# A decoder step with product-key experts: the first routed heads one by one, and two more gather buffers

## The chip, the cores and the metric

The kernel runs on one core of one Trainium2 chip. The core has five engines with instruction streams of their own: TensorE (PE, matmuls into PSUM), VectorE (DVE), ScalarE (ACT), GpSimd (POOL) and SyncE (SP, here only DMA issues). They meet through semaphores. The metric is the device time of one launch in microseconds, as the median of three runs. Beside it stands one profiled execution, of which the trace is.

## The reference

One step of a hybrid decoder layer for a prompt of 256 tokens (with 16 meta tokens ahead) and 32 sample tokens (8 sequences of 4), all in float32. What is cut to here:

```
h = rms_norm(x); z = h @ w_in                       # columns: qa ka va qb kb vb gb lr(16) gate_a gate_b
ya = sliding-window attention(qa, ka, va)
yb = gated linear attention(qb, kb, vb, decay(lr @ w_gate_up))      # also updates a state per sample
x += (sigmoid(gate_a) * (ya @ w_a) + sigmoid(gate_b) * (yb @ w_b)) @ w_out
h = rms_norm(x)
q = h @ w_peer_q                                    # 8 heads x 2 halves x 64
s = q . sub_keys                                    # 128 keys for each half
16 best of each half -> 256 sums -> 16 best pairs -> 16 expert numbers, softmax weights
act = gelu(u[expert] . h);  x += sum(weight * act * v[expert])      # rows of 1024 from 16384 experts
y = rms_norm(x)
```

Every token takes 8 heads x 16 experts, and for each expert a row of u and a row of v: 288 tokens x 128 x 8 KB is 302 MB of gathered rows.

## The kernel before, in words

**Tiles.** A and B are 128 prompt rows each, C holds the 32 sample rows (and the meta rows for the mixer). Weights come through a ring of three 2 MB slots and four more slots in memory that is free later. `UNITS` lists the loads in order, each with its slot and with the event that SP waits for before it issues the load. TensorE's results up to the gathers are the jobs of `psum_jobs()`; job n lies in bank n modulo 8 and waits until job n - 8 has been drained by DVE ("v") or ACT ("a").

**The mixer** takes the first 210 us. Projections run eight contraction steps deep (`rows_of`, `cols_of`); a float32 matmul shows as two instructions. `sample_update(m)` computes, for head m of four, the outer products by which the sample state grows, from a block-diagonal value tile `vblk` that GpSimd makes; DVE adds them (`sample_state`).

**Routing.** A unit is 32 gathers of 128 rows: unit 0 is tile C (its 32 rows with 8 heads), units 1 to 4 are tile A with two heads each, 5 to 8 tile B. For each unit DVE runs `route_step` 0 to 13: five steps of best keys, six of best sums, two of expert numbers, the weights with an Exp on ACT in between. TensorE turns the result (`spread_lists`), DVE writes `idx` and `wT`, and only then may GpSimd issue the unit's gathers. Unit 0 is routed alone; the steps of unit n from 2 on run between dots from q = 38 + 16 (n - 2), one step to a dot; those of unit 1 from q = 17 to 27.

**The gather loop** runs over q = 0 to 287 on all engines at once:
- POOL: `gather(q)` fetches 128 rows of 8 KB into a buffer once `combine` has read the buffer's last content. Gathers 0 to 23 use four buffers, later ones eight; some of these lie where `mT` and weights were, so gather 24 also waits for the job `wB3`.
- PE: `spread_rows(k)` puts the rows of h that q needs into PSUM (two 512-column matmuls), for two gathers at a time in tiles A and B (`SHARED`). PSUM has room for two; a spread waits for the dot two spreads before.
- DVE: `dot(q)`, 1024 products summed into one activation input a row.
- ACT: Gelu, weight, and the 32-column matrix `wz`.
- PE: `combine(q)`, four matmuls side by side, adds the weighted v rows to the sums.

Between them stand the jobs of `WORK`, each with the q at which TensorE does it and the q at which it is drained: `za1` to `zb7` (branch projections, 8 instructions each), `wA0` to `wB3` (output projection, 16 each), `hA`, `hB` (transposes of the normed rows), `pq`, `ps` (queries and scores of a unit), `list`. Tile A is normed after dot 15. Tile B is normed on DVE after dot 30, its two casts to the spread's format are on GpSimd after gather 34. The second half of the query weights (`wq1`, ring slot 0) stays until the last unit.

## Time and profile before

| | us |
|---|---|
| median of 3 runs | 1014.48 |
| lowest, highest | 1013.63, 1016.08 |
| profiled execution, whole | 1016.8 |
| its span in the trace | 1014.9 |
| mean granted TensorE clock | 0.715 of full |

The span is 1.9 us shorter than the execution's own time: it begins with the first and ends with the last profiled instruction. Rows name the program line (L585 is line 585), the engine, the operation, the tile written and the tiles read. Brackets at the end of a row give the idle time before it and what ended it.

### The profile page before, as it was taken

The page shows a single profiled execution, that of the slowest core. Times are in us where ns is not written, and L with a number is a line of the kernel's source. Part 1 is how long each engine was busy: PE and PEld are TensorE (multiplying, and loading weights), DVE is VectorE, ACT ScalarE, POOL GpSimd, SP SyncE. Part 2 cuts the span into 40 slices and gives each one's busy share as a digit, 9 for nine tenths or more (in the row PEclk, how much of TensorE's full clock was granted, in tenths as well). Part 3 has the DMA queues.
Part 4 walks back from the last instruction along what each step waited for, and adds up shares of the span by engine and source line. Part 5 has one row for each costly group of instructions (what it writes and reads, how often), then busy time and mean ns, then how long its engine had stood idle before and what let it go on. Part 6 is the DMA issues. An engine that isn't in the chain of part 4 may idle for free.

```text
span 1014.9 us, 13633 instructions
## 1 busy us (share of the span) xinstructions
PE 760.1 (75%) x4549; PEld 385.5 (38%) x4549; DVE 591.7 (58%) x1467; ACT 371.9 (37%) x1148; POOL 302.6 (30%) x322
## 2 busy tenths in 40 slices
PE   6999999998898357677776877576666666666664
PEld 5677776577566132332332432121111111111111
DVE  2122444363545758897998889856455454545453
ACT  2140532141223345448443434434333333333343
POOL 3000000211222344343443343343333333333330
PEclk9999999798999557765866757565555555555555
DMA  9822248606985979999999999999999999999993
GB/s 326 281 107 86 82 127 289 213 21 249 361 323 194 378 298 424 426 427 426 426 427 426 426 428 425 426 427 426 424 428 426 427 426 428 427 426 426 425 426 133
DMA packets 67610, 347.44 MB, mean 342 GB/s; under 512 B 8867, under 2 KB 14086, under 8 KB 30662
## 3 DMA queue, kind: packets, MB, share of 16 engines
...
q8 instruction: 37, 0.61, 0.2%
...
## 4 chain that ended last, share of the span: by engine, by line
DMA 38%; PE 33%; DVE 12%; issue 9%; ACT 6%; POOL 0%; DVEq 0%; SPq 0%; POOLq 0%; ACTq 0%
DMA uv<-in_peer_uv,idx 38%; PE ps L631 11%; PE ps L1010 5%; DVE uv L1817 4%; PE ps L1022 3%; PE ps L956 2%; PE ps L735 2%; ACT wz L1276 1%; ACT acts L1273 1%; PE ps L716 1%; PE ps L623 1%; ACT acts L1269 1%; PE ps L866 1%; PE ps L943 1%; DVE pick L1745 1%
## 5 line engine op out<-in xcount | busy, mean ns | idle before, releaser
L1817 DVE CUSTOM_DVE_ANT_0 uv<-ps,uv 128x1024 f32<-128x1024 f32 x288 | 350.7, 1221 | 197.1 <-DMA uv<-in_peer_uv,idx 185.9
L1010 PE MATMUL ps<-uv,wz 128*32 128x256 f32 x2304 | 280.6, 576 | 227.2 <-ACT wz L1276 226.7
L585 POOL DMA_INDIRECT uv<-in_peer_uv,idx x288 | 274.2, 952 | 491.6 <-PE ps L1010 429.3
L1010 PEld LDWEIGHTS ps<-uv,wz 128*32 128x32 f32 x2304 | 55.1, 132 | 416.7 <-ACT wz L1276 404.2
L1269 ACT ACTIVATE acts<-dots 128x1 f32<-128x1 f32 x288 | 58.2, 202 | 398.8 <-DVE dots L1817 398.5
L631 PE MATMUL ps<-hT,ring 128*128 128x256 f32 (+3 forms) x528 | 131.6, 410 | 0.0
L631 PEld LDWEIGHTS ps<-hT,ring 128*128 128x128 f32 (+1 forms) x528 | 101.1, 194 | 26.6 <-issue 3.9
L1276 ACT ACTIVATE wz<-cst,acts 128x32 f32<-128x32 f32 x288 | 92.5, 321 | 9.4
L1273 ACT ACTIVATE acts<-acts,wT 128x1 f32<-128x1 f32 x288 | 84.8, 295 | 9.4
L987 PE MATMUL ps<-hlb,e 128*128 128x512 f32 x128 | 76.7, 700 | 0.0
L987 PE MATMUL ps<-hla,e 128*128 128x512 f32 x128 | 66.1, 610 | 0.0
L548 POOL TENSOR_TENSOR vblk<-vb,cst 32x1024 f32<-32x1024 f32 x4 | 7.5, 1886 | 157.8 <-PE ps L866 101.4
L987 PEld LDWEIGHTS ps<-hlb,e 128*128 128x128 f32 x128 | 31.6, 307 | 50.6 <-issue 49.8
L987 PEld LDWEIGHTS ps<-hla,e 128*128 128x128 f32 x128 | 27.2, 265 | 40.7 <-issue 28.8
L1817 DVE DVE_READ_ACCUMULATOR2_ANT dots<- 128x1 f32 x288 | 23.9, 83 | 0.0
L956 PEld LDWEIGHTS ps<-hT,ring 128*128 128x128 f32 x128 | 19.5, 245 | 3.2 <-issue 3.2
L956 PE MATMUL ps<-hT,ring 128*128 128x128 f32 x128 | 20.2, 332 | 0.0
L1269 ACT ACT_TABLE_LOAD x14 | 18.0, 1283 | 0.2
L956 PEld LDWEIGHTS ps<-hT,tslot 128*128 128x128 f32 x128 | 15.9, 206 | 2.8 <-issue 2.8
L956 PE MATMUL ps<-hT,tslot 128*128 128x128 f32 x128 | 16.7, 292 | 0.0
L943 PE MATMUL ps<-cst,lists 128*128 128x16 f32 x72 | 12.8, 314 | 4.8 <-DVE lists L1770 4.8
L735 PE MATMUL ps<-ybT,tslot 128*128 128x256 f32 x64 | 15.6, 389 | 0.0
...
## 6 DMA issues: line engine op xcount, KB each, us to landing
ring<-in_w_in SPq DMA_DIRECT2D x8, 2048.0 KB, 8.3
uv<-in_peer_uv,idx POOLq DMA_INDIRECT x288, 15.3
ring<-in_w_out SPq DMA_DIRECT2D x2, 2048.0 KB, 9.9
tslot<-in_w_out SPq DMA_DIRECT2D x2, 2048.0 KB, 19.9
tslot<-in_w_branch_a SPq DMA_DIRECT2D x2, 1024.0 KB, 10.6
tslot<-in_w_branch_b SPq DMA_DIRECT2D x1, 2048.0 KB, 17.5
tslot<-in_w_peer_q SPq DMA_DIRECT2D x1, 2048.0 KB, 8.2
ring<-in_w_peer_q SPq DMA_DIRECT2D x1, 2048.0 KB, 10.4
```

The costliest lines, as they stand in the source:

```text
L585: pool.indirect_dma_start(uv[s][:, :], None, peer_uv, bass.IndirectOffsetOnAxis(ap=idx[:, u, at:at + 1], axis=0)).then_inc(uv_landed[s], 16)
L631: ins = pe.matmul(bank[0:n, 0:width], w[:, k, c0:c0 + n], hT[:, k, 0:width], start=(k == 0), stop=(k == KT - 1))
L735: ins = pe.matmul(out, w[:, j, mt * P:mt * P + P], rows[:, j, 0:AB], start=(j == 0), stop=(j == 3))
L943: ins = pe.matmul(bank[:, 16 * k:16 * k + 16], lists[:, k].rearrange("p i k -> p (i k)"), C_("gcol"), start=True, stop=True)
L956: ins = pe.matmul(bank[:, hh * P:hh * P + P], w[:, k, c0:c0 + P], hT[:, k, COL[t]:COL[t] + P], start=(k == 0), stop=(k == KT - 1))
L987: ins = pe.matmul(ps[:, 2 * (k % 2) + n, :], e8[:, v, :], rows[:, cols], start=True, stop=True)
L1010: ins = pe.matmul(ps[32 * c:32 * c + 32, bank, c0:c0 + 256], wz[q % NS], uv[s][:, D + 256 * c:D + 256 * c + 256], start=opens, stop=True, ...
L1022: ins = pe.matmul(out[:, 0:256], mT[:, k, COL[t]:COL[t] + P], w[:, k, c0:c0 + 256], start=(k == 0), stop=(k == KT - 1))
L1269: act.activation(acts[:, 0, s:s + 1], dots[:, s:s + 1], ACT.Gelu).then_inc(gelu_done, 1)
L1273: act.activation(acts[:, 1, s:s + 1], acts[:, 0, s:s + 1], ACT.Copy, scale=wT[:, u, at:at + 1]).then_inc(factored, 1)
L1276: act.activation(wz[s], C_("slots")[:, 32 * (g % 4):32 * (g % 4) + 32], ACT.Copy, scale=acts[:, 1, s:s + 1]).then_inc(wz_ready, 1)
L1817: dve.tensor_tensor_reduce(u, rows, u, 1.0, 0.0, ALU.mult, ALU.add, dots[:, s:s + 1]).then_inc(dotted, 1)
```

## The change

1. **Two more buffers.** Gathers 0 to 23 go round six buffers (`slot_of`). The new ones, `uv8` and `uv9`, lie in ring slot 0, on top of `wq1`. That unit is loaded a second time, as `wq1b`, once 24 gathers have been combined; heads 4 to 7 read it.
2. **Unit 1 head by head.** `half_step(w, step)` routes one head of unit 1; head 0 in gathers 17 to 22, head 1 in 23 to 28. Each has its own list (`la1`, `lb1`). The gathers of unit 1 take first the 16 of head 0, then those of head 1 (`pick_of`), so that a spread serves one gather and not two.
3. **Tile B later.** Its squares, norm, transposes, casts and low parts move from q = 29 to 53 to q = 55 to 74; `quarter_rows` goes to q = 80 to 87. Jobs `wB1` to `wB3` go from 16, 17, 19 to 17, 19, 21, and six branch jobs shift by one place.
4. **Gate projection `gr6`** is computed ahead of `list0` and not behind it.
5. **The low-rank projection** loses its own matmuls: its 16 columns ride with the key and value projection (272 columns instead of 256), ACT copies them, and three transposes turn them. The load `gb` waits for `kv2` instead of `lrT`.
6. **The sample state** is updated for two heads at a time, each head in its own 64 columns of the array; four DVE additions over 128 partitions take the place of eight over 64. GpSimd makes `vblk` for two heads ahead.
7. The load of `gffn` is issued right behind `wo1b`, because `wq1b` now stands last in the queue.

The diff, cut to its changed lines:

```diff
--- before.py
+++ after.py
@@ -109,8 +109,8 @@
-    jobs += [("hT2.0", "v"), ("hT2.1", "v"), ("kv1", "a"), ("kv2", "a"), ("lrT", "v")]
-    jobs += [(f"qc{j}", "a") for j in range(AG)]
+    jobs += [("hT2.0", "v"), ("hT2.1", "v"), ("kv1", "a"), ("kv2", "a")]
+    jobs += [("qc0", "a"), ("qc1", "a"), ("lrT", "v"), ("qc2", "a"), ("qc3", "a")]
@@ -126,10 +126,9 @@
-             ("us1.1", "v"), ("o1", "v"), ("woC", "v"), ("us2.0", "v"), ("us2.1", "v"), ("sqC", "a"), ("ybT0", "v"),
-             ("us3.0", "v"), ("us3.1", "v"), ("ybT1", "v"), ("hTC", "v"), ("gr0", "a"), ("pqC", "a"), ("pqTC", "a"),
+             ("us1.1", "v"), ("o1", "v"), ("woC", "v"), ("sqC", "a"), ("ybT0", "v"), ("ybT1", "v"), ("hTC", "v"), ("gr0", "a"), ("pqC", "a"), ("pqTC", "a"),
...
-    jobs += [(f"gr{m}", "a") for m in range(2, 6)] + [("list0", "x"), ("gr6", "a"), ("gr7", "a"), ("za0", "v"),
+    jobs += [(f"gr{m}", "a") for m in range(2, 7)] + [("list0", "x"), ("gr7", "a"), ("za0", "v"),
@@ -142,9 +141,9 @@
-UNITS = [("kv", 0, None), ("q", 1, None), ("vb", 2, None), ("gb", 0, "lrT"), ("qkb", 1, "qc3"), ("ga0", 2, "vbT3"),
+UNITS = [("kv", 0, None), ("q", 1, None), ("vb", 2, None), ("gb", 0, "kv2"), ("qkb", 1, "qc3"), ("ga0", 2, "vbT3"),
...
-         ("wo1", 5, "o2"), ("wq0", 6, "o1"), ("wq1", 0, "woC"), ("wo0b", 2, "gr7"), ("wo1b", 3, "za7")]
+         ("wo1", 5, "o2"), ("wq0", 6, "o1"), ("wq1", 0, "woC"), ("wo0b", 2, "gr7"), ("wo1b", 3, "za7"), ("wq1b", 0, "sample gathers")]
@@ -158,7 +157,7 @@
-    return q % 4 if q < WIDER else q % NS
+    return (0, 1, 2, 3, NS, NS + 1)[q % 6] if q < WIDER else q % NS
@@ -169,18 +168,25 @@
-    if TILE_OF[q // GROUPS] == C:
+    if q // GROUPS == 0:
...
+    if q // GROUPS == 1:
+        return i % 16, i // 16
...
-SHARED = [8 if TILE_OF[q // GROUPS] == C else 2 for q in range(NQ)]
+SHARED = [(8, 1)[q // GROUPS] if q < 2 * GROUPS else 2 for q in range(NQ)]
...
-FIRST_ROUTE = {17: (0, 1), 18: (2, 3), 19: (4, 5), 20: (6,), 21: (7,), 22: (8,), 23: (9,), 24: (10,), 25: (11,),
-               26: (12,), 27: (13,)}
+HALF_ROUTE = ((0, 1), (2, 3), (4, 5, 6), (7, 8, 9), (10, 11), (12,))
+FIRST_ROUTE = {17 + 6 * w + i: (w, steps) for w in range(2) for i, steps in enumerate(HALF_ROUTE)}
+def lists_made(n):
+    return n + 1 if n == 0 else n + 2
@@ -193,20 +199,18 @@
-    if n == 1:
-        return FIRST_ROUTE.get(q, ())
...
-MERGE_AT = (-1, -1, 0, 0, 1, 2, 3, 4, 5, 6, 7, 8, 9, 9)
+MERGE_AT = (-1, 0, 0, 1, 1, 2, 3, 4, 5, 6, 7, 8, 9, 9)
...
-         ("ps1", "a", 16, 16, 7), ("wB1", "v", 16, 18, 5), ("wB2", "v", 17, 19, 6), ("wB3", "v", 19, 20, 5),
-         ("list1", "v", 27, 27, 6), 
-("hB0", "a", 31, 31, 5), ("hB1", "a", 32, 32, 5), ("pq2", "a", 33, 34, 5),
+         ("ps1", "a", 16, 16, 7), ("wB1", "v", 17, 18, 5), ("wB2", "v", 19, 20, 6), ("wB3", "v", 21, 22, 5),
+         ("la1", "v", 22, 22, 7), ("lb1", "v", 28, 28, 7), 
+("hB0", "a", 57, 57, 5), ("hB1", "a", 58, 58, 4), ("pq2", "a", 33, 34, 5),
@@ -293,6 +297,8 @@
+        (vblk1,), _ = place(h_at + 4096, ("vblk1", [SAMP, DEC_B, BV]))
+        vblks = (vblk, vblk1)
@@ -325,10 +331,14 @@
-        uv = (uv0, uv1, uv2, uv3, uv4, uv5, uv6, uv7)
+        (uv8, uv9), _ = place(ring_at, ("uv8", [P, 2 * D]), ("uv9", [P, 2 * D]))
+        uv = (uv0, uv1, uv2, uv3, uv4, uv5, uv6, uv7, uv8, uv9)
...
...
+        def lr_rows(t):
+            return fst[:, t].rearrange("p a b -> p (a b)")
@@ -460,6 +470,9 @@
+                elif last == "sample gathers":
+                    sp.wait_ge(combined, WIDER)
@@ -479,6 +492,8 @@
+                if unit == "wo1b":
+                    sp.dma_start(gffn[:, :], g_ffn[0:1, :].broadcast_to([P, D])).then_inc(gffn_landed, 16)
@@ -540,16 +554,16 @@
+            pool.wait_ge(filled, AT["spv1"] + 1)
...
-                if m:
-                    pool.wait_ge(filled, AT[f"us{m - 1}.1"] + 1)
-                    pool.wait_ge(vblk_ready, m)
+                if m == 2:
+                    pool.wait_ge(filled, AT["us0.1"] + 1)
...
-                pool.tensor_tensor(vblk[:, :, :], src,
+                pool.tensor_tensor(vblks[m % 2][:, :, :], src,
...
-            pool.wait_ge(filled, AT["us3.1"] + 1)
+            pool.wait_ge(filled, AT["o1"] + 1)
@@ -569,8 +583,12 @@
-                if q % GROUPS == 0:
-                    pool.wait_ge(listed, u + 1)
+                if q == GROUPS:
+                    pool.wait_ge(listed, 2)
+                elif q == GROUPS + 16:
+                    pool.wait_ge(listed, 3)
+                elif q % GROUPS == 0:
+                    pool.wait_ge(listed, lists_made(u))
@@ -591,7 +609,7 @@
-                if q == 34:
+                if q == 66:
@@ -648,14 +666,20 @@
-                rows_of("kv", f"kv{t}", t, 0, 256)
+                rows_of("kv", f"kv{t}", t, 0, 256 + RANK)
...
-            cols_of("kv", "lrT", 256, RANK, NT)
...
+                if j == 1:
+                    bank = open_("lrT")
+                    need(pe, "kv2")
+                    for t in TILES:
+                        rr = ROWS[t]
+                        ins = pe.transpose(bank[0:RANK, COL[t]:COL[t] + rr], lr_rows(t)[0:rr], ident[0:rr, 0:rr])
+                    close(ins)
@@ -857,13 +881,17 @@
-            def sample_update(m):
+            def sample_update(p):
...
-                pe.wait_ge(vblk_ready, m + 1)
+                pe.wait_ge(vblk_ready, 2 * p + 2)
...
-                    bank = open_(f"us{m}.{i}")
-                    close(pe.matmul(bank, ke[0:SAMP, C, m // 2, :], vblk[:, 4 * i:4 * i + 4, :], start=True, stop=True))
+                    bank = open_(f"us{p}.{i}")
+                    for hh in range(2):
+                        lanes = slice(BK * hh, BK * hh + BK)
+                        ins = pe.matmul(bank[lanes, :], ke[0:SAMP, C, p, lanes], vblks[hh][:, 4 * i:4 * i + 4, :],
+                                        start=True, stop=True)
+                    close(ins)
@@ -933,21 +959,30 @@
-            for mt in range(2, 6):
+            for mt in range(2, 7):
...
-                pe.wait_ge(routed, n + 1)
+                pe.wait_ge(routed, lists_made(n))
...
+            def spread_half(bank, w):
+                pe.wait_ge(routed, 2 + w)
+                for i in range(2):
+                    ins = pe.matmul(bank[:, 16 * i:16 * i + 16], lists[:, 2 * i + w].rearrange("p i k -> p (i k)"),
+                                    C_("gcol"), start=True, stop=True)
+                return ins
...
-                unit, w = f"wq{h0 // 4}", slot(f"wq{h0 // 4}", KT)
+                unit = "wq1b" if h0 >= 4 else "wq0"
+                w = slot(unit, KT)
@@ -966,7 +1001,6 @@
-            second_gate(6)
@@ -1114,7 +1150,9 @@
-                copy(qkv[0:r, t, 512:768], drains(f"kv{t}")[0:r, 0:256], f"kv{t}")
+                bank = drains(f"kv{t}")
+                act.activation(lr_rows(t)[0:r], bank[0:r, 256:256 + RANK], ACT.Copy)
+                copy(qkv[0:r, t, 512:768], bank[0:r, 0:256], f"kv{t}")
@@ -1268,8 +1310,12 @@
-                if q % GROUPS == 0:
-                    act.wait_ge(weights_listed, u + 1)
+                if q == GROUPS:
+                    act.wait_ge(weights_listed, 2)
+                elif q == GROUPS + 16:
+                    act.wait_ge(weights_listed, 3)
+                elif q % GROUPS == 0:
+                    act.wait_ge(weights_listed, lists_made(u))
@@ -1327,17 +1374,19 @@
-                for n in range(1, N_UNITS):
+                if q in FIRST_ROUTE and 10 in FIRST_ROUTE[q][1]:
+                    half_exp(FIRST_ROUTE[q][0])
+                for n in range(2, N_UNITS):
...
-                if q == 29:
+                if q == 55:
...
-                if 64 <= q < 72:
-                    quarter_rows(q // 68, q % 4)
+                if 80 <= q < 88:
+                    quarter_rows((q - 80) // 4, q % 4)
@@ -1605,14 +1654,13 @@
-            def sample_state(m):
-                lanes = slice((m % 2) * BK, (m % 2) * BK + BK)
+            def sample_state(p):
...
-                    job = f"us{m}.{i}"
+                    job = f"us{p}.{i}"
...
-                    part = s0[lanes, m // 2, 4 * i:4 * i + 4, :]
-                    release(dve.tensor_tensor(part, part, bank[lanes], ALU.add), job)
+                    part = s0[:, p, 4 * i:4 * i + 4, :]
+                    release(dve.tensor_tensor(part, part, bank, ALU.add), job)
@@ -1761,13 +1807,37 @@
-                dve.wait_ge(w_exp, n + 1)
+                dve.wait_ge(w_exp, lists_made(n))
...
...
+            def half_step(w, step):
+                if step < 5:
+                    best_keys(1, step, (w,))
+                elif step < 11:
+                    best_sums(step - 5, (w,))
+                    if step == 10:
+                        since(links[0])
+                        dve.tensor_tensor(rt[:, 2 + w, :], fv[:, w, :], fv[:, w, 0:1].broadcast_to([P, TOPK]),
+                                          ALU.subtract).then_inc(fv_ready, 1)
+                elif step == 11:
+                    for stage in range(6):
+                        numbers(w, stage)
+                else:
+                    since(links[0])
+                    dve.wait_ge(w_exp, 2 + w)
+                    link(dve.tensor_reduce(wsum[:, 0, w:w + 1], rt[:, 2 + w, :], AX_X, ALU.add))
+                    link(dve.reciprocal(wsum[:, 1, w:w + 1], wsum[:, 0, w:w + 1]))
+                    link(dve.tensor_scalar(rt[:, 2 + w, :], rt[:, 2 + w, :], wsum[:, 1, w:w + 1], None, ALU.mult))
+                    mine = C_("rowsel").unsqueeze(2).broadcast_to([P, 8, TOPK])
+                    dve.tensor_tensor(lists[:, w], rt[:, w, :].unsqueeze(1).broadcast_to([P, 8, TOPK]), mine, ALU.mult)
+                    dve.tensor_tensor(lists[:, 2 + w], rt[:, 2 + w, :].unsqueeze(1).broadcast_to([P, 8, TOPK]), mine,
+                                      ALU.mult).then_inc(routed, 1)
@@ -1806,6 +1876,12 @@
+            def take_half(w, bank):
+                cols = slice(16 * w, 16 * w + 16)
+                dve.tensor_copy(idx[:, 1, cols], bank[:, 0:16]).then_inc(listed, 1)
+                return dve.tensor_copy(wT[:, 1, cols], bank[:, 16:32])
@@ -1883,16 +1967,17 @@
-                if q == 30:
+                if q == 56:
...
-                    if job != "list1":
+                    if job not in ("la1", "lb1"):
...
-                if q in (28, 53):
-                    low_rows(int(q > 28))
+                if q in (29, 74):
+                    low_rows(int(q > 29))
...
-                if "list1" in work_until("v", q):
-                    drain_work("list1", q)
+                for job in ("la1", "lb1"):
+                    if job in work_until("v", q):
+                        drain_work(job, q)
```

## Rows read from the trace of the kernel before

**Rows 1.** The page, parts 1 and 2: busy time; memory rate in 40 slices.
```profile
PE 760.1 (75%) x4549; PEld 385.5 (38%) x4549; DVE 591.7 (58%) x1467; ACT 371.9 (37%) x1148; POOL 302.6 (30%) x322
...
GB/s 326 281 107 86 82 127 289 213 21 249 361 323 194 378 298 424 426 427 426 426 427 426 426 428 425 426 427 426 424 428 426 427 426 428 427 426 426 425 426 133
```

**Rows 2.** Stage windows: length, then busy us by engine, clock, DMA share, GB/s.
```profile
233.00:284.00 51.00, 46.39 (x245) 33.74 (x245) 22.61 (x46) 11.05 (x36) 13.35 (x14) 0.95 0.89 344
284.00:330.00 46.00, 42.39 (x265) 31.18 (x263) 22.96 (x67) 14.04 (x39) 11.47 (x12) 1.00 0.69 242
330.00:402.00 72.00, 38.92 (x268) 17.02 (x268) 51.76 (x136) 31.90 (x92) 29.39 (x30) 0.65 0.92 363
402.00:670.00 268.00, 197.36 (x1234) 84.82 (x1234) 234.43 (x687) 124.47 (x386) 101.12 (x107) 0.67 1.01 426
```

**Rows 3.** Timeline of DVE (start, us, what): dots 35 and 46.
```profile
373.69 1.22 DVE L1817 CUSTOM_DVE_ANT_0 uv<-ps,uv 128x1024 f32<-128x1024 f32 x1 [1.43 <-DMA uv<-in_peer_uv,idx]
...
402.34 1.23 DVE L1817 CUSTOM_DVE_ANT_0 uv<-ps,uv 128x1024 f32<-128x1024 f32 x1 [0.53 <-DMA uv<-in_peer_uv,idx]
```

**Rows 4.** Timeline of GpSimd: gathers 0, 24, 32 and tile B's cast.
```profile
234.46 1.05 POOL L585 DMA_INDIRECT uv<-in_peer_uv,idx  x1 [21.51 <-DVE idx L1790]
...
330.61 0.94 POOL L585 DMA_INDIRECT uv<-in_peer_uv,idx  x1 [2.65 <-PE ps L1010]
...
356.07 0.95 POOL L585 DMA_INDIRECT uv<-in_peer_uv,idx  x1 [10.25 <-DVE idx L1790]
...
365.62 2.02 POOL L566 CAST hlb<-h 128x1024 fp32r<-128x1024 f32 x2 [5.58 <-DVE h L1683]
```

**Rows 5.** The chain that ended last (start, us, what), first projections.
```profile
16.84 7.24 PE ps L623 x32
24.08 20.78 PE ps L631 x80
```

**Rows 6.** Timeline of TensorE from list 0 to job wB3.
```profile
231.59 1.70 PE L943 MATMUL ps<-cst,lists 128*128 128x16 f32 x8 [4.76 <-DVE lists L1770]
...
233.13 9.85 PE L631 MATMUL ps<-hT,ring 128*128 128x256 f32 x32
...
251.06 0.64 PE L1010 MATMUL ps<-uv,wz 128*32 128x256 f32 x8
...
285.53 3.69 PE L1022 MATMUL ps<-ring,mT 128*128 128x256 f32 x16 [0.45 <-issue]
...
325.49 3.72 PE L1022 MATMUL ps<-tslot,mT 128*128 128x256 f32 x16
```

**Rows 7.** The same chain from 189 to 206 us.
```profile
189.34 1.91 PE ps L866 x4
...
193.31 2.85 PE ps L866 x4
...
197.64 5.20 PE ps L631 x16
...
202.84 3.63 PE ps L716 x64
```

**Rows 8.** The page, part 6: a weight load, us to landing.
```profile
ring<-in_w_peer_q SPq DMA_DIRECT2D x1, 2048.0 KB, 10.4
```

**Rows 9.** DMA issues of 240 to 300 us: KB each, us to landing.
```profile
ring<-in_w_out SPq DMA_DIRECT2D x1, 2048.0 KB, 10.6
tslot<-in_w_out SPq DMA_DIRECT2D x1, 2048.0 KB, 27.6
```

**Rows 10.** Timeline of DVE: routes of units 0 and 1 begin.
```profile
213.52 0.87 DVE L1700 MAX8 sv<-sc 128x8 f32<-128x128 f32 x4 [2.67 <-ACT sc L1087]
...
317.34 0.87 DVE L1700 MAX8 sv<-sc 128x8 f32<-128x128 f32 x4 [7.96 <-ACT sc L1298]
```

**Rows 11.** The page, part 5: combines and spreads (busy, mean ns).
```profile
L1010 PE MATMUL ps<-uv,wz 128*32 128x256 f32 x2304 | 280.6, 576 | 227.2 <-ACT wz L1276 226.7
...
L987 PE MATMUL ps<-hla,e 128*128 128x512 f32 x128 | 66.1, 610 | 0.0
```

More of the change, by code:

```diff
@@ L350, in hybrid_step @@
         y_out = [sem(f"y_out{i}") for i in range(len(FINALS))]
-        uv_landed = [sem(f"uv_landed{s}") for s in range(NS)]
+        uv_landed = [sem(f"uv_landed{s}") for s in range(NS + 2)]
         filled = sem("bank_filled")
@@ L1058, in work @@
                     ins = spread_lists(out, n)
+                elif job in ("la1", "lb1"):
+                    ins = spread_half(out, int(job == "lb1"))
                 else:
@@ L1709, in _, with best_keys @@
             half_done, sum_done, number_done = [[0, 0], [0, 0]], [0, 0], [0]
-            def best_keys(n, stage):
-                for w in range(2):
+            def best_keys(n, stage, heads=(0, 1)):
+                for w in heads:
                     for c in range(2):
@@ L1718, in best_keys, with best_sums @@
                             si[:, w, c, :]))
-            def best_sums(stage):
-                for w in range(2):
+            def best_sums(stage, heads=(0, 1)):
+                for w in heads:
                     since(sum_done[w])
@@ L1839, in routing @@
             def routing(q):
-                for n in range(1, N_UNITS):
+                w, steps = FIRST_ROUTE.get(q, (0, ()))
+                if q == 17:
+                    work_need(dve, "ps1")
+                for step in steps:
+                    half_step(w, step)
+                for n in range(2, N_UNITS):
                     steps = steps_at(n, q)
```

22 lines of the change are left out of this document (12 added, 10 removed).

## The prediction

> **What bounds the kernel now.** I first read the page. No engine is full over the span, TensorE is at 75%, but the rate of memory traffic stands at 424 to 428 GB/s from the sixteenth slice on, that is from about 380 us to the last slice [rows 1]. The reader is to see a plateau there and a ragged stretch before it. Second, the stage windows: 344, 242 and 363 GB/s in the first three, 426 in the fourth [rows 2]. One gather moves 128 rows of 8 KB, 1.049 MB, so at 426 GB/s it takes 2.46 us, and 288 of them take 709 us of the span. From dot 46, which waited for its gather [rows 3], the rest is transfers back to back: what is gained before it moves the end one for one, an added byte costs its time, and no engine is worth anything there as long as it keeps up.
>
> So the question is how much transfer time is lost between gather 0 and dot 46. By the windows it is 51 x (1 - 344/426) = 9.8 us, 46 x (1 - 242/426) = 19.9 us and 72 x (1 - 363/426) = 10.6 us, 40 us in all [rows 2]. Third, GpSimd's timeline tells what each loss waits for: gather 24 for TensorE (a combine by the profile; the program has it wait for output job wB3 too), gather 32 10.25 us for the list of unit 1, and the cast for tile B 5.58 us for DVE with gather 35 behind it [rows 4]. In the middle stage TensorE is busy 42.4 of 46 us at full clock [rows 2]: there it is the bound, not the buffers. Fourth, the chain of waits ahead of gather 0 runs over TensorE up to the route of unit 0.
>
> **The change, ahead of gather 0.** The low-rank projection has 16 of the 80 instructions in the 20.78 us piece, 4.16 us; instead 48 instructions grow from 256 to 272 columns, 7.24/32 x 48 x 16/256 = 0.7 us, and three small transposes take some 0.4 us [rows 5]. TensorE is the chain here, so 3.1 us are saved; the two short copies on ACT are beside it. Bounds: 2.5 to 3.5.
>
> The sample state's update keeps 16 instructions, but each fills half of the columns. Whether two such halves run side by side is shown in the four-quarter combine: 8 instructions of 256 columns in 0.64 us, where 16 full ones take 3.69 us [rows 6]. So a pair of heads costs about what one head did, and the 1.91 us and 2.85 us pieces at 189 and 193 us with the wait between them vanish; the transpose of the sample rows waits for its norm instead, and gate projection 0 can start about 4 us sooner than 197.64 [rows 7]. If the halves did not overlap, the two kept updates would be 1.9 us longer each and nothing would be gained. GpSimd now owes two more products before the second pair; the second ends about 0.5 us after TensorE wants it. The gain is cut further: the sample's query projection at 202.84 also needs the second half of the weights, issued when the output projection closes at 189.3 and landing 10.4 us later [rows 7, 8]. It can start at about 200.3. I take 2.5 us, between 0 (no overlap) and 4. Gather 0 thus moves 5.6 us up.
>
> **From gather 0 to gather 24** (times below are before's clock, without those 5.6 us). Gate projection 6 goes ahead of list 0, into a wait of 4.76 us for DVE. The two that follow the list now take 9.85 us, more than 2 x 3.69, so in part at the lower clock; one takes 3.5 to 4.9 [rows 6]. One branch job also leaves the stretch ahead of combine 0. Combine 0 moves from 251.1 to about 245.3.
>
> The two buffers: with four, gather 4 waits for combine 0. With six the transfers run on, and the short waits of dots for their gathers in that stretch go. A branch job has 8 instructions like the 16 of an output job, 3.69 us [rows 6]: TensorE's own work is 3.7 + 0.6 = 4.3 us for a gather with two branch jobs and 2.4 to 2.6 for one with one. By it the first output job (285.53 now) starts near 278, 7.5 us sooner. From there TensorE needs 4.3 us a gather against 2.46 of transfer, and buffers are worth nothing: the lead of two gathers is spent waiting.
>
> Deeper gathers also press on the weight loads. The first reload landed in 10.6 us while gathers were held back, the second, beside a full gather queue, in 27.6 [rows 9]: the same 2 MB. The output jobs need the second one at 294 now and at 286 then, and it would land at 286 to 288. I charge 1.5 us, 0 to 4. In the Trainium skill, "DMA: Bandwidth & Descriptors", Queues, rings and completion order, the engines take turns between queues packet by packet, whatever issued them. By that rule both reloads would land in about 25 us; the trace agrees for one of them.
>
> The scores of unit 1 reach DVE at 317.3 [rows 10], then near 309.7. A whole route is 17.9 us: it begins at 213.52 and TensorE gets the lists just before 231.59 [rows 6, 10]; half of one is 9. Output jobs wB1 to wB3 sit at gathers 17, 19, 21 instead of 16, 17, 19, and gather 24 still waits for the last. From 309.7: four dots of 1.3, route steps of 5.6 (half of the 10.5 us that steps 0 to 9 took for unit 0, plus short waits) and drains of 0.8 give dot 21 at 321.3; with ACT's 1.1, a combine and the 3.7 us job, wB3 ends at 326.7, plus 1.5 for the weights 328.2. It ends at 329.2 now [rows 6]. Gather 24 is issued at 329.3 instead of 330.6 [rows 4]: seven of the 7.5 us are given back because wB3 now stands behind two more gathers and the first half of a route.
>
> **From gather 24 to dot 46.** Here the large part comes. List 1's first half is there at gather 22, its second at 28, so the 10.25 us wait goes; gathers 24 to 31 are issued in 10 us and 32 follows on a buffer. Tile B's norm, transposes and casts move to gathers 55 to 66, so the 5.58 us go too. Their work is the same (two ACT table loads, 1.3 us of DVE, 2 us of GpSimd, ahead of gather 67), and with eight buffers in flight it should be covered; uncovered it would cost up to 5 us. Before, dot 46 comes 71.7 us after the issue of gather 24 [rows 3, 4]. After, it is 5.9 us for the first landing (gather 35, issued behind the cast at 367.8, alone in the queue, has its dot at 373.7 [rows 3, 4]), 22 x 2.46 = 54.1, and 2.1 MB of query weights fetched again, 4.9 us: 64.9 us. 329.3 + 64.9 = 394.2, against 402.3: 8.1 us. The weights are wanted at gather 46 and would land by 360.
>
> **The unshared spreads.** In unit 1 each gather gets its own, 32 in place of 16, of two instructions at 610 ns [rows 11]. TensorE's share is then 2 x 0.61 plus the combine, 8 at 576 ns but four abreast, 1.1: 2.3 us a gather, below 2.46. Query jobs and lists add about 11 us over the unit, which would put it at 2.6 if the clock stayed at its low level; it was granted 0.67 in that stage, and the stage with the busiest TensorE had the full clock [rows 2]. DVE was busy 234 of 268 us there [rows 2]. I charge 1 us, 0 to 10.
>
> Beside that, "TensorE: Matmul & The Clock Gate" of the Trainium skill, Part 1, has the clock at 1.2 or 2.4 GHz by how busy the array has been. All of unit 1 at the lower level would charge about 5 us, all at the higher none; the trace shows grants between.
>
> **Sum.** 5.6 + 8.1 - 1 = 12.7 us, so the span of 1014.9 goes to 1002.2 and the profiled execution, with 1.9 us around the span, from 1016.8 to 1004.1. The median of the runs, 1014.48, stands 2.3 us below that execution: 1001.8.
>
> **The rivals.**
> (a) The first half works, unit 1 does not: late spreads, the late tile B and the reload's waits eat the 8.1 us and only the start's 5.6 or less remain. For it: 17.9 us of route and 16 dots of 1.22 + 0.08 take 38.7 of the 39.4 us in which 16 gathers land. Against it: DVE was busy 234 of 268 us in that stage and memory traffic never fell [rows 2], so lags were made good. 1014.5 - 5.6 = 1008.9.
> (b) Slower: TensorE becomes the bound of unit 1. A dot needs a spread that starts after the dot two before; if a spread, combine and the waits between them make one gather 3.0 us, that is 0.54 x 32 = 17 us, more than the gain. It decides from 2.86 us a gather (0.40 x 32 = 12.7). At 3.0 the time is 1018.7. Against it: only half clock and serial waits together reach it.
> (c) Larger gain: no weight wait, halves overlap fully, wB3 early, and only the losses of TensorE's own stage are left. That is 1.5 from the start, 1.5 of weight wait, 1 of unit 1 and 2 of wB3 on top: 995.7.
> (d) The change does not do what it says: buffers stay idle since list or wB3 holds gather 32 anyway. Only the start's 5.6 less 4.9 us of added transfer is left: 1013.8.
>
> **Numbers.** Forecast 0.60, (c) 0.14, (a) 0.12, (b) 0.07, (d) 0.07. The forecast's own range is 997 to 1006. Leaving out (b), (d) and the outer edge of the others, the range is 993 to 1010. What the measurement can tell from no change is 0.3%, 3 us. Faster 0.86, same 0.07, slower 0.07.
>
> **What would show it.** Gather 0 issued near 228.9; list 0's matmul followed by one gate projection; combine 0 near 239.7; gather 24 near 323.7; no wait of gather 32 for DVE; dot 46 near 389.5; the query reload landing well before gather 46; windows of 426 GB/s from about 325 on. The forecast is wrong if DMA's share falls below 0.97 in the stretch of unit 1, if gather 24 comes later than 328, or if TensorE idles for the output weights.

## The result and the profile after

The changed kernel is slower by 0.6%: 1020.86 us (median of five runs, 1017.83 to 1027.08) against 1014.48 us before. The ratio is 1.0062, with a 95% interval of 1.0035 to 1.009. The profiled execution took 1017.83 us (span 1015.8) and is the fastest of its five, so the two traces differ by 0.9 us in their spans, where the medians differ by 6.4. Forecast were a span of 1002.2 and a median of 1001.8.

**The page after**, parts 1, 2 and 6; it answers to [rows 1, 8, 9].

```profile
PE 743.7 (73%) x4568; PEld 378.7 (37%) x4568; DVE 591.7 (58%) x1472; ACT 374.9 (37%) x1154; POOL 301.6 (30%) x322
...
GB/s 326 297 90 131 36 139 277 213 21 335 422 304 120 271 424 425 426 426 426 426 422 426 426 426 415 427 427 426 424 427 426 426 427 425 428 426 427 425 426 146
...
ring<-in_w_out SPq DMA_DIRECT2D x2, 2048.0 KB, 18.9
tslot<-in_w_out SPq DMA_DIRECT2D x2, 2048.0 KB, 22.1
ring<-in_w_peer_q SPq DMA_DIRECT2D x2, 2048.0 KB, 20.5
```

The tenth to twelfth slice, where the new buffers work, have 335, 422 and 304 GB/s instead of 249, 361 and 323. The thirteenth and fourteenth have 120 and 271 instead of 194 and 378. The changed kernel reaches the plateau in the fifteenth slice, the kernel before (298 there) in the sixteenth. So the transfers come earlier and then stop, and what was gained is lost again.

**Windows of the kernel after**, the four stages of [rows 2] and five slices of 5 us:

```profile
233.00:284.00 51.00, 45.91 (x268) 31.82 (x266) 27.56 (x54) 12.70 (x43) 15.76 (x17) 1.00 1.01 412
284.00:330.00 46.00, 33.42 (x198) 24.17 (x198) 18.61 (x54) 13.40 (x36) 7.04 (x8) 0.93 0.52 191
330.00:402.00 72.00, 42.63 (x282) 19.85 (x278) 50.33 (x141) 27.91 (x82) 26.43 (x28) 0.74 0.90 370
402.00:670.00 268.00, 192.00 (x1252) 83.75 (x1252) 236.58 (x694) 129.28 (x393) 102.98 (x108) 0.72 1.01 425
...
315.00:320.00 5.00, 2.09 (x21) 0.89 (x19) 3.89 (x16) 0.82 (x3) 0.00 (x0) 1.00 0.53 198
320.00:325.00 5.00, 5.00 (x19) 4.06 (x16) 1.00 (x2) 0.82 (x3) 0.00 (x0) 0.66 0.00 0
325.00:330.00 5.00, 1.61 (x19) 0.41 (x17) 4.30 (x16) 1.41 (x4) 0.00 (x0) 1.00 0.00 0
330.00:335.00 5.00, 5.00 (x19) 4.12 (x16) 3.02 (x6) 3.01 (x6) 0.00 (x0) 0.66 0.01 2
335.00:340.00 5.00, 2.05 (x16) 1.08 (x15) 3.39 (x14) 0.35 (x2) 2.83 (x3) 1.00 0.41 121
```

In the first stage 412 GB/s instead of 344: 51 x 68/426 = 8.1 us of transfer gained. In the second 191 instead of 242, 5.5 us lost, and TensorE, busy 42.4 of 46 us before, is busy 33.4. For 15 us, from 320 to 335, nothing is transferred at all, while TensorE and DVE take turns at being busy. That is two engines that wait for each other.

**Timeline of GpSimd after**, gathers 23, 24 and 32, for [rows 4]:

```profile
313.23 0.94 POOL L603 DMA_INDIRECT uv<-in_peer_uv,idx  x1 [6.59 <-PE ps L1044]
336.26 0.94 POOL L603 DMA_INDIRECT uv<-in_peer_uv,idx  x1 [22.09 <-PE ps L1056]
...
346.25 0.95 POOL L603 DMA_INDIRECT uv<-in_peer_uv,idx  x1 [0.30 <-issue]
```

Gather 24 waits 22.09 us for an output job (L1056), where 2.65 us stood before, and is issued 5.7 us later than before [rows 4]. Gather 32 no longer waits for a list: that part did what the change says.

**Timeline of TensorE after**, output jobs wA2 and wB1 to wB3 (L1056) and the combines ahead of wB2 and wB3 (L1044), then **of DVE after**, where it adds wB1 to wB3 to `x`, and the same three additions **before**; for [rows 6]:

```profile
285.89 5.38 PE L1056 MATMUL ps<-tslot,mT 128*128 128x256 f32 x16 [3.40 <-DMA tslot<-in_w_out]
...
312.32 3.72 PE L1056 MATMUL ps<-ring,mT 128*128 128x256 f32 x16
...
319.52 0.64 PE L1044 MATMUL ps<-uv,wz 128*32 128x256 f32 x8 [2.91 <-ACT wz L1322]
320.09 5.41 PE L1056 MATMUL ps<-tslot,mT 128*128 128x256 f32 x16
...
329.45 0.64 PE L1044 MATMUL ps<-uv,wz 128*32 128x256 f32 x8 [3.38 <-ACT wz L1322]
330.02 5.41 PE L1056 MATMUL ps<-tslot,mT 128*128 128x256 f32 x16
```

```profile
316.07 0.42 DVE L1906 TENSOR_TENSOR x<-x,ps 128x256 f32<-128x256 f32 x1 [2.98 <-PE ps L1056]
325.53 0.42 DVE L1906 TENSOR_TENSOR x<-x,ps 128x256 f32<-128x256 f32 x1 [4.53 <-PE ps L1056]
335.46 0.42 DVE L1906 TENSOR_TENSOR x<-x,ps 128x256 f32<-128x256 f32 x1 [2.34 <-PE ps L1056]
```

```profile
320.44 0.42 DVE L1830 TENSOR_TENSOR x<-x,ps 128x256 f32<-128x256 f32 x1
324.39 0.42 DVE L1830 TENSOR_TENSOR x<-x,ps 128x256 f32<-128x256 f32 x1 [0.44 <-PE ps L1022]
329.25 0.42 DVE L1830 TENSOR_TENSOR x<-x,ps 128x256 f32<-128x256 f32 x1 [1.44 <-PE ps L1022]
```

The same 16 instructions take 3.72 us at full clock and 5.38 to 5.41 when part of them runs at the lower level (granted 0.66 in the slices of wB2 and wB3). wB2 and wB3 begin only after a dot has been combined, and that combine waits for ACT behind the dot (2.91 and 3.38 us). The next dot stands on DVE behind the job's addition, which waits for the job: 9.85 us of such waits on DVE, and 1.88 before.

**The chain of waits after**, ahead of gather 0, for [rows 5, 7]:

```profile
42.35 1.53 PE ps L687 x12
...
133.32 3.72 DVE sm L1541
139.05 3.46 PE ps L649 x16
...
185.70 12.15 DMA ring<-in_w_peer_q
197.99 5.26 PE ps L740 x64
```

The first line began at 45.36 before. The second is new in the chain, and so is the load of the second query weights.

### The profile page after: what moved, and what is told of

Read it like the earlier page. It is cut to its first block, busy times and chain, and to the rows that moved or that the text cites. A ratio compares the mean times of both kernels' runs of the same rounds, so it can differ in the third digit from the quotient of the medians.

```text
span 1015.8 us, 13671 instructions
## 1 busy us (share of the span) xinstructions
PE 743.7 (73%) x4568; PEld 378.7 (37%) x4568; DVE 591.7 (58%) x1472; ACT 374.9 (37%) x1154; POOL 301.6 (30%) x322
## 4 chain that ended last, share of the span: by engine, by line
DMA 44%; PE 28%; DVE 13%; issue 9%; ACT 6%; POOL 0%; DVEq 0%; SPq 0%; POOLq 0%; ACTq 0%
DMA uv<-in_peer_uv,idx 39%; PE ps L649 9%; DVE uv L1893 4%; PE ps L1044 4%; DMA tslot<-in_w_out 3%; PE ps L1056 2%; PE ps L991 2%; ACT wz L1322 1%; ACT acts L1319 1%; PE ps L759 1%; PE ps L740 1%; PE ps L641 1%; DMA ring<-in_w_peer_q 1%; ACT acts L1311 1%; DVE pick L1791 1%
## 5 line engine op out<-in xcount | busy, mean ns | idle before, releaser
L1044 PE MATMUL ps<-uv,wz 128*32 128x256 f32 x2304 | 270.7, 557 | 226.2 <-ACT wz L1322 225.6
L1044 PEld LDWEIGHTS ps<-uv,wz 128*32 128x32 f32 x2304 | 54.0, 130 | 410.4 <-ACT wz L1322 398.3
L649 PE MATMUL ps<-hT,ring 128*128 128x256 f32 (+2 forms) x512 | 123.2, 399 | 0.0
L649 PEld LDWEIGHTS ps<-hT,ring 128*128 128x128 f32 x512 | 96.2, 190 | 22.5 <-issue 1.2
L1021 PE MATMUL ps<-hla,e 128*128 128x512 f32 x160 | 76.3, 567 | 9.7 <-DVE dots L1893 9.2
L1021 PEld LDWEIGHTS ps<-hla,e 128*128 128x128 f32 x160 | 31.3, 245 | 53.9 <-DVE dots L1893 28.7
L1056 PE MATMUL ps<-tslot,mT 128*128 128x256 f32 x64 | 19.9, 481 | 3.4 <-DMA tslot<-in_w_out 3.4
L1056 PEld LDWEIGHTS ps<-tslot,mT 128*128 128x128 f32 x64 | 15.4, 246 | 8.0 <-issue 4.7
L1906 DVE TENSOR_TENSOR x<-x,ps 128x256 f32<-128x256 f32 x8 | 3.4, 421 | 25.6 <-PE ps L1056 25.6
L991 PEld LDWEIGHTS ps<-hT,ring 128*128 128x128 f32 x128 | 16.7, 215 | 2.4 <-issue 2.4
L991 PE MATMUL ps<-hT,ring 128*128 128x128 f32 x128 | 17.4, 302 | 0.0
```

The source lines that it names most:

```text
L649: ins = pe.matmul(bank[0:n, 0:width], w[:, k, c0:c0 + n], hT[:, k, 0:width], start=(k == 0), stop=(k == KT - 1))
L991: ins = pe.matmul(bank[:, hh * P:hh * P + P], w[:, k, c0:c0 + P], hT[:, k, COL[t]:COL[t] + P], start=(k == 0), stop=(k == KT - 1))
L1021: ins = pe.matmul(ps[:, 2 * (k % 2) + n, :], e8[:, v, :], rows[:, cols], start=True, stop=True)
L1044: ins = pe.matmul(ps[32 * c:32 * c + 32, bank, c0:c0 + 256], wz[q % NS], uv[s][:, D + 256 * c:D + 256 * c + 256], start=opens, stop=True, ...
L1056: ins = pe.matmul(out[:, 0:256], mT[:, k, COL[t]:COL[t] + P], w[:, k, c0:c0 + 256], start=(k == 0), stop=(k == KT - 1))
```

## One table for all runs

Every kernel here is the one before or the one after with some parts exchanged, so four stretches of each profiled execution, cut at gather 0, dot 13, dot 46 and the last dot, tell where a difference lies. Times in us; "ratio" is that of the medians to the kernel before on the same chip, with its 95% interval. The kernels e1 to e12 ran 6 to 13 times each, on four chips, so medians of different chips are best compared by that ratio.

| kernel | gather 0 at | to dot 13 | to dot 46 | to last dot | median | ratio |
|---|---|---|---|---|---|---|
| before | 234.46 | 59.4 | 108.5 | 601.2 | 1014.48 | |
| after | 230.57 | 51.7 | 121.7 | 600.4 | 1020.86 | 1.0062 [1.0035, 1.009] |
| e1 | 231.61 | 52.0 | 109.2 | 602.4 | 1009.24 | 0.9962 [0.9939, 0.9985] |
| e2 | 231.79 | 51.3 | 106.6 | 602.1 | 1007.22 | 0.9938 [0.9917, 0.9959] |
| e3 | 230.35 | 53.0 | 109.5 | 600.1 | 1008.95 | 0.9951 [0.9926, 0.9975] |
| e4 | 235.67 | 52.2 | 114.4 | 602.5 | 1012.56 | 0.9977 [0.996, 0.9995] |
| e5 | 233.12 | 54.3 | 105.2 | 601.1 | 1006.47 | 0.9918 [0.9888, 0.9949] |
| e6 | 230.75 | 52.9 | 107.0 | 601.3 | 1004.52 | 0.9903 [0.9868, 0.9938] |
| e7 | 231.91 | 60.9 | 107.9 | 601.3 | 1014.61 | 1.0 [0.9983, 1.0016] |
| e8 | 233.49 | 53.6 | 106.5 | 601.1 | 1008.01 | 0.9936 [0.9915, 0.9958] |
| e9 | 232.12 | 52.7 | 109.9 | 601.8 | 1009.04 | 0.9948 [0.9927, 0.9969] |
| e10 | 231.96 | 57.4 | 107.8 | 600.7 | 1014.43 | 1.0015 [0.9996, 1.0035] |
| e11 | 228.16 | 51.5 | 105.9 | 602.1 | 1005.88 | 0.9916 [0.9889, 0.9942] |
| e12 | 231.02 | 51.5 | 108.0 | 599.5 | 1004.66 | 0.9908 [0.988, 0.9936] |

The last stretch is 599.5 to 602.5 us in all of them: transfers back to back, as [rows 3] said. Gather 0 alone differs by 2.6 us between executions of programs that are the same up to there (before, e7 and e10: 231.9 to 234.5), and by 5.3 us between the nine with the changed start (after, e1 to e6, e8, e9: 230.4 to 235.7), so a single pair of traces measures the start badly.

## The experiments

**e1: the wait for wB3 at gather 28.** Buffers 4 to 7, which lie in `mT` and the weights, are first written by gathers 28 to 31; the wait stands at gather 24.

```diff
-                if q == WIDER:
+                if q == WIDER + 4:
                     pool.wait_ge(work_filled, WORK_AT["wB3"] + 1)
```

> The change, but the wait for output job wB3 stands at gather 28 and not at gather 24: gathers 24 to 27 go into the first four buffers, which lie on nothing that wB3 reads. Theory G (the gate: after the change wB3 ends at 335.4 us and gather 24 comes at 336.3, while memory traffic was nought from 320 to 335): four gathers of 2.46 us fill that hole, so 8 to 10 us faster than the change, some 1011. Rival T (the extra traffic and the unshared spreads of unit 1 are what costs): the hole would be filled, but the end moves by less than 2 us, some 1019 to 1021.

Gather 24 was issued at 316.15, 20 us earlier, and gather 28 took over the wait (334.88). Dot 46 came at 392.86, 11.2 us sooner, and the median is 11.6 us below that of the changed kernel. So the wait at gather 24 is on the path, and it holds four transfers that nothing else holds. The jobs themselves come no sooner relative to their scores: from the first route step of unit 1 (309.66) to the end of wB3 (334.07) are still 24.4 us.

**e2: wB1 to wB3 at their old places.**

```diff
-("wB1","v",17,18,5),("wB2","v",19,20,6),("wB3","v",21,22,5)
+("wB1","v",16,18,5),("wB2","v",17,19,6),("wB3","v",19,20,5)
```

> The change, but jobs wB1, wB2 and wB3 at gathers 16, 17 and 19 as before the change. Theory G: wB3 ends about 10 us sooner (near 325 us), gather 24 is issued near 326, and the end comes 7 to 10 us sooner, some 1012. Rival T: below 2 us.

The three jobs, timeline of TensorE in e2:

```profile
308.91 3.62 PE L1056 MATMUL ps<-ring,mT 128*128 128x256 f32 x16
313.03 3.72 PE L1056 MATMUL ps<-tslot,mT 128*128 128x256 f32 x16
317.68 3.72 PE L1056 MATMUL ps<-tslot,mT 128*128 128x256 f32 x16
```

They come close together and at full clock. From DVE's first route step of unit 1 (309.74) to the end of wB3 are 11.7 us; after the change they were 24.5, before it 11.9. Gather 24 is issued at 322.24. Three entries of a table, and 13.6 us of the median (12.6 by the ratios). That is well above the 7 to 10 us expected; the expectation had gather 24 near 326.

**e3: four buffers, no second fetch.** The routing of unit 1 and everything else stay as after the change.

```diff
-    return (0, 1, 2, 3, NS, NS + 1)[q % 6] if q < WIDER else q % NS
+    return q % 4 if q < WIDER else q % NS
...
-         ..., ("wq1b", 0, "sample gathers")]
-                unit = "wq1b" if h0 >= 4 else "wq0"
+                unit = "wq1" if h0 >= 4 else "wq0"
```

> The change, but with four buffers for gathers 0 to 23 and no second load of the query weights. Theory G adds that the deeper queue pays nothing: 4.9 us of traffic are saved and output job wA2 waits less for its weights (3.4 us plus a slower clock behind it), against a lead of two gathers that is lost anyway: 4 to 9 us faster than the change, 1012 to 1017. If the two buffers were worth what they cost, it would be the same as the change or slower.

The two output weights land in 24.1 and 26.8 us instead of 28.5 and 32.0 (DMA issues of both traces), wA2 waits for nothing and runs in 3.72 us, and dot 14 follows dot 13 by 4.2 us instead of 9.35. To dot 13 it takes 1.3 us longer than with six. The buffers gain 1.3 us, and cost 5.1 at dot 14 and 4.9 of transfer. Besides, wB3 runs at full clock here (3.72 us instead of 5.41). Together that is 10.4 of the 11.3 us by which the way from gather 0 to the last dot is shorter. The median, 1008.95, lies below the range expected.

**e4: six buffers, but `wq1b` isn't loaded.** The queries of heads 4 to 7 are computed with the first half's weights, so their work is there, but their own queries are left out together with the transfer.

```diff
-         ..., ("wq1b", 0, "sample gathers")]
-                unit = "wq1b" if h0 >= 4 else "wq0"
+                unit = "wq0"
```

> The change with its six buffers, but the query weights are not loaded a second time; heads 4 to 7 use the first half's weights, so this leaves out their own queries. It prices the 2 MB load alone. Theory G: memory traffic is the bound from gather 24 on, so 4.9 us go, 1016. Rival (the load is hidden in lags of DVE): under 1.5 us.

From gather 0 to the last dot 769.0 us instead of 773.9: 4.9 us, what 2.1 MB cost at 426 GB/s. The start of this execution was 5 us late, so its own time says little. The median is 8.3 us below that of the changed kernel, more than the transfer explains. The expectations of e1 to e4 count from that median, 1020.86, and all four came out lower than they said, by 1.8 to 4.8 us against their stated values (e3: against the lower bound, 3 us). From gather 0 to the last dot the four traces are 10.3, 13.9, 11.3 and 4.9 us shorter, so the median of the five runs may be some us too high to count from; that wasn't measured again.

**e5 and e6: the old places and the wait at gather 28 together**, with four buffers (e5) and with six (e6).

> The change with four buffers, no second load, wB1 to wB3 at gathers 16, 17, 19 and the wait for wB3 at gather 28: what the runs so far point to. Theory G: gather 24 follows combine 20 near 318 us, traffic is full from then on, no refetch: 1001 to 1005. If the three repairs fill one and the same hole, the rest is TensorE's stage and it stays where the best of them is, 1006 to 1009.

> The same with the six buffers and the second load of the change. It prices the two buffers once nothing holds gather 24. Theory G: they cost what they load and delay, 4.9 us of traffic and 2 to 3 us of waiting for weights, less at most 2.5 us of lead: 5 to 7 us slower than with four. Rival (buffers help once the gate is gone): equal or faster.

I expected six buffers to be 5 to 7 us slower than four once the output jobs are out of the way. That fell: 1004.52 against 1006.47, within each other's intervals. In e6 the 4.9 us of transfer are spent in time that e5 loses elsewhere: with four buffers gather 28 has to wait for combine 23 behind gather 27 and is issued 106.5 us after gather 0, with six 98.7, and between 325 and 350 us e6 moves 385 GB/s and e5 306, which is 25 x 79/426 = 4.6 us of transfer. The two beat the kernel before by 8 to 10 us. e6 contains the whole change but for two places; e5 also leaves out the two buffers.

**e8: the start alone.** The kernel before with parts 4 to 7 of the change: gate projection 6 ahead of list 0, the low-rank projection, the sample state, `gffn`.

> The kernel before with the parts ahead of gather 0 alone: low-rank columns with the key and value projection, sample state for two heads at a time, gate projection 6 ahead of list 0. The prediction had 5.6 us for gather 0 and 5.8 us more for combine 0; after the change gather 0 was 3.9 us sooner and combine 0 about 10. With four buffers and the old route, output jobs start up to 8 us sooner, and all that follows with them: 1005 to 1010. Rival (only the 3.9 us stay, since the buffers bound gathers 4 to 9): 1010.6.

1008.01 us, 6.5 below before. Its gain lies between gather 0 and dot 13: 53.6 us instead of 59.4, 60.9 and 57.4 in the three traces of programs with the old start. Of its parts only the place of gate projection 6 lies in that stretch, but it wasn't tried alone. Gather 0 itself is hardly earlier: 232.2 on the mean of the nine executions of after, e1 to e6, e8 and e9, 232.8 on the mean of before, e7 and e10. With executions 2.6 and 5.3 us apart, this 0.6 us isn't told from nothing, nor from 1 or 2 us.

**e7: the kernel before with unshared spreads in unit 1.**

```diff
-SHARED = [8 if TILE_OF[q // GROUPS] == C else 2 for q in range(NQ)]
+SHARED = [(8, 1)[q // GROUPS] if q < 2 * GROUPS else 2 for q in range(NQ)]
```

> The kernel before with one thing of the change: in unit 1 each gather has its own spread, 32 in place of 16. It prices the disputed cost by itself. The prediction charged 1 us, up to 10, and had a rival in which TensorE's share of 3.0 us a gather makes 17 us. The trace after the change has full traffic in that unit, so by theory G it is hidden: 1013 to 1015. By the rival: over 1025.

No difference (ratio 1.0, 0.9983 to 1.0016). The slower rival's mechanism isn't there, in this kernel at least.

**e9: e5 with the work of tile B at its old places** (squares 29, norm 30, `hB0` and `hB1` 31 and 32, casts 34, low parts 53, `quarter_rows` 64 to 71).

> The version with four buffers, old places and the wait at gather 28, but with tile B's squares, norm, transposes, casts and low parts at the old places (gathers 29 to 53). Before the change GpSimd waited 5.58 us there for DVE. Theory: with the list wait gone there is a queue of eight gathers to cover it, so it costs 1 to 4 us. Rival (the late tile B was the larger part of the gain behind gather 24): 5 us or more.

The cast, timeline of GpSimd in e9:

```profile
357.59 2.02 POOL L580 CAST hlb<-h 128x1024 fp32r<-128x1024 f32 x2 [11.92 <-DVE h L1729]
```

It waits 11.92 us for the norm with gather 35 and all others behind it. The windows of 330 to 402 show 369 GB/s instead of 389 in e5, 72 x 20/426 = 3.4 us, and the medians differ by 2.6, though their intervals overlap. So the later place of tile B is worth some 3 us by the traces.

**e10: the kernel before with the wait at gather 28.**

> The kernel before with the wait for wB3 at gather 28 alone. Before the change gather 24 also waits for combine 20 at about the same time, and the list of unit 1 holds gather 32 until 356 us whatever comes before it. Theory G (the gate's price came only with the change's placement of wB3 and the list was the wait that counted before): within 1.5 us of before, 1013 to 1015. If the gate by itself was already a loss: 4 us or more.

Nothing (1.0015, 0.9996 to 1.0035), and gather 24 is issued 36.8 us after dot 13 as before. Before, wB3 was done (329.2) when gather 24 had its buffer (330.6); the wait became costly only when the change moved wB3 back.

**e11: e6, and GpSimd's first two products wait for DVE.** The comparison of the starts had shown that DVE's multiply over 2048 elements, 2.29 us in all three traces with the old start, takes 3.71 us in all nine with the new one.

```diff
             pool.wait_ge(filled, AT["spv1"] + 1)
+            pool.wait_ge(qsz_ready, 1)
             for m in range(BH):
```

> This is the kernel of e6 (six buffers, wB1 to wB3 at their old places, the wait for wB3 at gather 28), with one more wait: GpSimd's first two value products wait until DVE has made qsz. Theory (GpSimd's products, moved to 131 us by the change, hold up DVE, whose multiply over 2048 elements takes 3.71 us in every execution of the changed start and 2.29 in every one of the kernel before): the multiply takes 2.29 us again, the 128x8 product before it 0.17 instead of 0.73, TensorE's wait of 1.78 us for sm goes, the output projection and the issue of the second query weights come 2.0 us sooner, and so gather 0: about 228.8 against 230.8 in e6, if the clock's levels fall the same way. Median 1002.5 (1001 to 1004.5), ratio 0.988. Rival (the long multiply comes from something else, such as banks or DMA): it stays at 3.7 us and the time at that of e6, 1004.5.

First GpSimd and DVE after the change (timelines), then DVE in e11:

```profile
131.13 3.75 POOL L562 TENSOR_TENSOR vblk<-vb,cst 32x1024 f32<-32x1024 f32 x2 [103.28 <-PE ps L830]
```

```profile
132.31 0.73 DVE L1537 TENSOR_TENSOR soft<-soft 128x8 f32<-128x8 f32 x1
133.08 0.20 DVE L1538 RECIPROCAL soft<-soft 128x8 f32<-128x8 f32 x1
133.32 3.71 DVE L1541 TENSOR_TENSOR sm<-sm,soft 128x2048 f32<-128x2048 f32 x1
```

```profile
131.67 0.17 DVE L1538 TENSOR_TENSOR soft<-soft 128x8 f32<-128x8 f32 x1
131.88 0.20 DVE L1539 RECIPROCAL soft<-soft 128x8 f32<-128x8 f32 x1
132.11 2.29 DVE L1542 TENSOR_TENSOR sm<-sm,soft 128x2048 f32<-128x2048 f32 x1
```

Two products of 1.87 us ran from 131.13 to 134.88. DVE's first operation began at 132.31 and ended at 133.04, when the first product was over. Its second began at 133.32 and lasted until 137.03, which is 134.88 plus 2.15. So each was held until the product then running had ended. With the products later both are back at 0.17 and 2.29, and gather 0 comes at 228.16, the earliest of all runs and 2.6 us ahead of e6; 0.9 of that was there before these two operations began. The 2 us can be read from the trace, but not from the medians: 1002.5 was expected, 1005.88 came out, and e6 has 1004.52 on another chip. The Trainium skill has this, in "SBUF — State Buffer", Who interferes with whom: a VectorE instruction with two inputs in SBUF and a GpSimd instruction that reads SBUF exclude each other for the whole instruction, and the second one waits. These traces agree.

**e12: e11, and SP writes the two states only when the second query weights have landed.**

```diff
                 if unit == "wq1":
+                    sp.wait_ge(unit_landed[SLOT_OF["wq1"]], landed_at["wq1"])
                     sp.wait_ge(states_ready, 4 * 5)
```

> The kernel of e11, and SP issues the writes of the two states (1.2 MB) only when the second query weights have landed. Theory (after the change the sample's query projection waits 5.7 us for those weights, whose 12.1 us are two loads of 2 MB and the writes sharing 400 GB/s): without the writes beside them they land in 9.2 to 9.8 us, the query projection starts 2.7 us sooner than in e11 and list 0 and gather 0 with it, less up to 1 us if GpSimd's memset behind the writes becomes late; gather 0 near 226.5, median 1000.5. Rival (the weights' landing is bound by their own packets on the queue, not by what shares the memory's rate): the landing stays at 11 to 12 us and nothing moves, or gather 0 comes later since the memset of the key tile waits for the writes: 1002.5 to 1005.

The weights landed in 11.4 us instead of 11.8, not in 9.5: this theory fell, the writes aren't what slows them. GpSimd's memset behind the writes became late (it ends at 205.9 and is in the chain), and gather 0 came at 231.02. Why the second query weights take 10.4 to 12.6 us in all these kernels stays open. They are issued 1.1 to 3.0 us behind the first half, and after some 2 us of silence the queue moves about 400 GB/s, so the two halves may only share it. It speaks for this that from the issue of the first half to the landing of the second are 12.9 to 13.9 us in twelve of the fourteen traces (15.2 and 15.4 in e8 and e4), 13.3 in e12 too; but it wasn't tried alone.

## Why the prediction was wrong

The span was forecast at 1002.2 and came out at 1015.8. By stretches: gather 0 came 1.7 us late, dot 13 stood where it was forecast (51.7 us after gather 0, forecast 59.4 - 7.5 = 51.9), gather 24 came 11.0 us later after dot 13 than forecast, dot 46 2.9 later after gather 24, and the last stretch was 1.8 us shorter. Besides, the five runs of the changed kernel have their median 3.0 us above the profiled execution, where I had taken 2.3 below. That part is scatter between executions, and no trace explains it.

**The step that failed** is "from 309.7: four dots of 1.3, route steps of 5.6 and drains of 0.8 give dot 21 at 321.3; wB3 ends at 326.7", with its conclusion "gather 24 is issued at 329.3 instead of 330.6". It counted DVE's own work and set TensorE's job beside it. But dot, activation, combine, job and addition stand in one circle, in which each waits for the one before it, and meanwhile no transfer runs ahead, since gather 24 and all after it are held. It isn't the held gathers that make the circle long: in e1, where gathers 24 to 27 are free, it takes 24.4 us as well. From the scores to the end of wB3 I had 17.0 us; it was 24.5. Of the 7.5, 3.4 are two jobs at the lower clock, and the rest lies in the 9.85 us in which DVE waited for jobs (1.88 for the same three additions before). e2 shows the cause: with the jobs at 16, 17 and 19 the same piece takes 11.7. A slip beside it: by the prediction's own 329.3 and 330.6 it is 6.2 of the 7.5 us that are given back, not seven. And by the tables of both kernels two branch jobs shift by one place (za2 and za4), not six; one of them is the one that leaves the stretch ahead of combine 0, so the forecast doesn't hang on it.

**The weights' wait** was charged 1.5 us, with bounds of 0 and 4. It was 3.40 us of waiting and 1.7 of lower clock in wA2 (5.38 instead of 3.7 us). That makes 5.1, over the upper bound: the wait was mis-sized, and the lower clock behind it was left out. In the Trainium skill, "DMA: Bandwidth & Descriptors", Queues, rings and completion order, the engines take turns between queues. By the rule that I weighed both reloads are slow beside a full gather queue; these traces agree with that, they took 28.5 and 32.0 us. The about 25 us that I put beside it weren't worked out, and the row of 27.6 [rows 9] was too low for both as well.

**The start** was forecast to move gather 0 by 5.6 us. The pair of traces shows 3.9, the mean over all traces 0.6. The low-rank projection gave its 3.0 (42.35 instead of 45.36, forecast 3.1), but GpSimd's two products then held DVE for 2.0 (e11). "GpSimd now owes two more products" was looked at from their end, not from whom they meet. The halves of the sample state do run side by side: 8 instructions take 1.93 us, where 4 full ones took 1.91. Behind the output projection the load is what bounds. The query projection waits 5.73 us for it (e11: 5.34), begins at 197.99 and then runs in 5.26 us instead of 3.63 [rows 7], which is the price of the lower clock (granted 0.68 from 198 to 203 us). Of this I had the wait, with a landing of 10.4 us where it took 12.15, and not the clock.

**What held.** Combine 0 (239.89, forecast 239.7) and the rest up to dot 13: 7.7 us, forecast 7.5. e8 has 5.7 of them without the new buffers and with the old places of the branch jobs, so little of it is the buffers' merit. The wait of gather 32 for a list is gone. Tile B's late work is worth some 3 us (e9). From gather 24 to dot 46 were 67.8 us against 64.9, a miss of 2.9 whose cause stays open, and the unshared spreads cost nothing in e7, where I had 1. The sum seems to fit e6, the kernel without the late wB jobs and the early wait: from gather 0 to the last dot were 769.0 us before; 7.5 and 0.6 less and 1 more is the 761.9 that I forecast, and e6 has 761.2. But that is luck. In e6 gather 24 comes 35.8 us after dot 13, where I had 43.0, and dot 46 comes 71.2 us after gather 24, where I had 64.9.

**The rivals.** None had this mechanism. (b) put the loss in unit 1, at 1018.7; the time is near, the place is wrong, and e7 speaks against it: unshared spreads in the kernel before cost nothing. After the change, too, the transfers ran at 426 GB/s from 362 to 446 us. Nearly all dots of unit 1 lie there, and (b) had TensorE hold them up. (a) and (d) had the gain eaten behind gather 24. (d) named wB3, but as a bound on the buffers' use and not as a chain that the change makes longer. The text's own signs were right: it named a gather 24 after 328 and TensorE idle for the output weights, and both happened (336.3, and 3.40 us).

**How the cost is shared out** can't be told by one sum. Taking back the places of wB1 to wB3 (e2), the wait at gather 24 (e1) or the buffers (e3) gives 13.6, 11.6 and 11.9 us back, each alone. All three together (e5) give 14.4 and not 37.1, so they overlap in the main. I read them as one loss with several conditions: the jobs are late, gathers wait for them, and the weights come late too. e3 also takes away 4.9 us of transfer. The start's parts gain 6.5 (e8), and the rest of the change takes 12.9 in the form given, and by the medians gives 1.5 to 3.5 more in the form of e5 and e6, which their intervals don't separate from e8.

## What to carry to other kernels

When a job that frees memory is moved behind more steps of a loop, work out the circle through every engine that it now stands in, at the lower clock too, and ask what runs ahead meanwhile; and put the wait for the memory at the first instruction that writes it. Before you move an operation on GpSimd or DVE, look at what the other one does at the new time. Compare starts over several executions: one pair of traces here showed 3.9 us where the means over twelve differ by 0.6.

## What the runs showed of the chip

A load of 2 MB of output weights landed in 10.6 to 12.1 us beside held-back gathers (before, e7, e10). Beside gathers in flight it took 21.2 to 28.7 us with four buffers (e3, e5, e8, e9 and the second loads of before, e7 and e10), and 28.3 to 32.0 with six (after, e1, e2, e4, e6, e11, e12). The job wA2 ran in 5.38 us after waits of 2.09 to 3.82 us in four traces (after, e4, e6, e12), and in 3.69 after waits of 2.47 to 3.13 us in three (e1, e2, e11), so a short stall sometimes costs 1.7 us more than its length. Two DVE instructions that began beside a GpSimd product ended only after it had (0.73 instead of 0.17 us, 3.71 instead of 2.29; e11), while the products took 1.9 us as elsewhere.
